# ScalarE writes a half-exchanged copy for the second kind of rotation in layer 0 of the second part

## The chip, the cores and the metric

The kernel runs on one NeuronCore of a Trainium2 chip. The metric is the time of one launch on the device, in microseconds (us). TensorE multiplies matrices into PSUM, eight banks of 128 partitions by 512 fp32 words; VectorE and ScalarE read PSUM and work on SBUF, 128 partitions wide; SyncE (SP) issues the loads of the weights. The engines run their own instruction streams in order and wait for one another on semaphores.

## The reference

The program is two blocks, run one after the other on 256 tokens of width 1024, all in fp32. The first has differential attention, a short convolution, memory attention and a mixture of experts, in two layers; the second starts from its output and adds a context of 256 tokens. What matters here is the input side of the second block's attention, in each of its two layers:

```python
def apply_rope(x, cos, sin):
    xf = x.astype(jnp.float32)
    half = HEAD_DIM // 2
    x1, x2 = xf[..., :half], xf[..., half:]
    c = cos[None, :, None, :]
    s = sin[None, :, None, :]
    return jnp.concatenate([x1 * c - x2 * s, x2 * c + x1 * s], axis=-1).astype(x.dtype)
...
def mixer_inputs(h, w_in, q_norm, k_norm, rope):
    ...
    qa = rms_norm(qa.reshape(b, l, A_Q_HEADS, HEAD_DIM), q_norm)
    ka = rms_norm(ka.reshape(b, l, A_KV_HEADS, HEAD_DIM), k_norm)
    ...
    if rope is not None:
        cos, sin = rope
        qa, ka = apply_rope(qa, cos, sin), apply_rope(ka, cos, sin)
        qc, kc = apply_rope(qc, cos, sin), apply_rope(kc, cos, sin)
    return qa, ka, va, fb, qc, kc, vc
```

A head has 64 numbers, and the rotation mixes its two halves of 32. There are two kinds of heads: global ones (`qa`, `ka`, normalised first) and windowed ones (`qc`, `kc`, not normalised). Only the tokens are rotated, not the context.

## The kernel before, in words

The second block keeps its projections with features on the partitions: `pj[:, n, 0:256]` holds chunk n, 128 features (two heads) of the 256 tokens; `pj[:, n, 256:512]` the same of the context in layer 0. Chunks 0 to 2 are the global queries and 3 the global keys, 4 the windowed keys and 5 to 7 the windowed queries, 8 and 9 the values of both kinds, 10 and 11 the input of the Fourier mix.

The order of the work is written out by hand, one function for each engine, and each engine runs its own in that order:

- **TensorE** projects chunk after chunk into two PSUM banks (0 and 1) in turn; before it writes a bank again it waits until ScalarE has read it. After chunk 4 it sums squares for the norm of the global heads, after chunk 6 it spreads the inverse roots over the partitions. After chunk 11 it begins the attention: units of one pair of heads and 128 queries, first of the global kind, then of the windowed kind. A step of that loop issues the scores of unit s, then, where they are due, the products of the Fourier mix (steps 0 and 1), the transposes of the probabilities of unit s-2 (line 1657) and the products with the values of unit s-3. The scores of the global units wait for the semaphore `s_rope`, counted up when VectorE has rotated that kind; from the third unit on scores also wait for the exponentials of the unit two before, whose banks they take.
- **ScalarE** evicts each bank into `pj` (`raw_copy`, shown in the profile as line 1723; queries are scaled by 1/8 on the way), squares chunks 0 to 3 (L2131), takes the root of their means (L2135), and after chunk 7 counts up `s_raw`. Then come chunks 8 to 11, two copies for the Fourier mix (L2159), and in the attention the exponentials of the scores (L2168) and the copies of the transposed probabilities out of PSUM (L2163). Before the first exponential it loads another table of functions (ACT_TABLE_LOAD).
- **VectorE** normalises chunks 0 to 3 (L3133) and then rotates chunks 0 to 7 in one loop: product with the cosines over 128 partitions (L3139), four products of 32 partitions each with the sines, each of which writes to the neighbouring 32 partitions (`quads`, L2205), and their sum (L3142). `sin2` already has the signs. Ahead of chunk 4 it waits for `s_raw`. After chunks 3 and 7 it makes a copy of the keys with its two heads exchanged (L3147) and counts up `s_rope`. Only after all eight chunks does it start on the attention: row maxima of the scores (L3164), sums and inverses, normalised probabilities (L3179).

All weights come through a ring of six slots in SBUF, `ring`. At this point slot 5 holds no weights but the rows of the layer norm that ended the first block (`ln_gain`, `ln_bias`, `rows_gained`), which VectorE has read before the norm of the heads; the next that is written there belongs to this layer's feed-forward.

## Time and profile before

| | us |
|---|---|
| median of 3 timed runs | 2276.39 (2276.06 to 2276.96) |
| the profiled execution | 2275.37 |
| its span | 2273.6 |
| TensorE busy | 2213.3 (97%) |
| VectorE busy | 1150.3 (51%) |
| ScalarE busy | 451.0 (20%) |
| mean granted clock of TensorE | 0.996 of full speed |

The profile is of one execution; its times run from the start of the span. The span is the time in which instructions ran, and the execution took 1.8 us more than that. Busy times say how much an engine did, not whether the end waited for it: for that the chain of the work that ended last is read, and the idle time of the engine that this chain runs on. "Releaser" is the instruction that ended an engine's wait.

### The profile page before, as it was taken

To read this page: it belongs to the slowest core of one execution; us is meant where nothing else is said; L and a number is where in the kernel's file an instruction comes from. 1 tells how busy PE (TensorE), PEld (TensorE's weight loads), DVE (VectorE), ACT (ScalarE), POOL (GpSimd) and SP (SyncE) were. 2 spreads that over 40 slices of the span, in tenths; PEclk is the share of its full clock that TensorE was granted. 3 is DMA by queue.
4 is the path that set the end of the run, shared out by engine and by line. 5 is a ranking of instruction groups with operands and counts; after the bars stand their busy time and mean duration, and the time that the engine had idled before them with its cause. 6 is when DMAs were issued, how large, how long until landed. Compare 5 with 4: busy or idle time off the path is not lost.

```text
span 2273.6 us, 24803 instructions
## 1 busy us (share of the span) xinstructions
PE 2213.3 (97%) x9837; PEld 1401.5 (62%) x9837; DVE 1150.3 (51%) x1938; ACT 451.0 (20%) x1027; POOL 3.1 (0%) x20
## 2 busy tenths in 40 slices
PE   9999999999999999999999998999999999999998
PEld 7765445544467765446444585788888888554453
DVE  3765874211137267752111247775556433577666
ACT  2002401211121014123111226420000102352110
POOL 0000000000000000000000000000000000000000
PEclk9999999999999999999999999999999999999999
DMA  8345844699984349335999902003222125303340
GB/s 348 143 185 229 363 165 167 254 423 428 427 336 148 148 174 423 144 148 208 418 429 427 418 5 112 1 1 111 75 77 86 53 101 196 137 10 148 139 176 19
DMA packets 36577, 454.71 MB, mean 200 GB/s; under 512 B 5240, under 2 KB 7146, under 8 KB 8810
## 3 DMA queue, kind: packets, MB, share of 16 engines
q1 hardware_dynamic: 33296, 449.85, 49.0%
q10 hardware_dynamic: 3162, 3.21, 0.4%
q8 instruction: 82, 1.34, 0.2%
q14 instruction: 37, 0.30, 0.0%
HBM read 452.00 MB, written 1.05 MB: 199 GB/s over the span
## 4 chain that ended last, share of the span: by engine, by line
PE 80%; DMA 8%; DVE 7%; DVEq 2%; issue 1%; ACT 1%; SPq 0%; POOLq 0%; POOL 0%; ACTq 0%
PE banks L579 77%; DMA ring<-in_w_exp_up 8%; PE banks L1657 1%; PE banks L732 1%; DVE tiny L3164 1%; DVE tiny L2497 1%; DVE ring L2948 1%; DVE arena L2511 0%; DVE arena L2205 0%; DVE ring L2242 0%; DVE arena L3179 0%; DVE arena L2216 0%; DVE banks L2494 0%; DVEq L2217 0%; PE banks L1122 0%
## 5 line engine op out<-in xcount | busy, mean ns | idle before, releaser
L579 PE MATMUL banks<-ring,arena 128*64 128x512 f32 (+2 forms) x3346 | 960.8, 545 | 15.3 <-DMA ring<-in_w_exp_up 6.2
L579 PEld LDWEIGHTS banks<-ring,arena 128*128 128x128 f32 (+1 forms) x3346 | 452.8, 166 | 492.7 <-issue 458.8
L579 PE MATMUL banks<-arena 128*128 128x128 f32 (+6 forms) x1568 | 237.9, 344 | 6.3 <-ACT arena L2168 2.7
L579 PE MATMUL banks<-X,ring 128*128 128x256 f32 x1024 | 223.6, 380 | 0.5 <-DVE arena L2450 0.5
L579 PEld LDWEIGHTS banks<-X,ring 128*128 128x128 f32 x1024 | 195.1, 191 | 29.1 <-issue 2.3
L579 PEld LDWEIGHTS banks<-arena 128*128 128x128 f32 (+2 forms) x1568 | 154.0, 174 | 64.9 <-issue 30.3
L579 PE MATMUL banks<-arena,ring 128*128 128x256 f32 (+1 forms) x736 | 178.7, 399 | 2.4 <-ACT arena L1999 2.3
L579 PEld LDWEIGHTS banks<-arena,ring 128*128 128x128 f32 x736 | 138.9, 190 | 38.7 <-issue 16.4
L2341 DVE TENSOR_TENSOR arena<-arena,banks 128x512 f32<-128x512 f32 x16 | 11.0, 687 | 279.9 <-ACT arena L1805 279.9
L579 PE MATMUL banks<-ring 128*128 128x256 f32 x616 | 137.0, 379 | 0.0
L579 PEld LDWEIGHTS banks<-ring 128*128 128x128 f32 x616 | 117.0, 190 | 16.3 <-issue 0.5
L2242 DVE TENSOR_TENSOR ring<-ring 128x2048 f32<-128x2048 f32 (+1 forms) x52 | 110.6, 2126 | 17.9 <-ACT arena L1767 12.5
L2948 DVE TENSOR_TENSOR ring<-ring 128x2048 f32<-128x2048 f32 (+2 forms) x40 | 85.3, 2132 | 31.0 <-PE banks L579 14.0
L579 PE MATMUL banks<-ring,X 128*128 128x512 f32 x192 | 85.1, 593 | 0.3 <-ACT wsums L1723 0.3
L579 PE MATMUL banks<-arena,wsums 128*128 128x256 f32 x320 | 72.3, 379 | 0.0
L579 PEld LDWEIGHTS banks<-arena,wsums 128*128 128x128 f32 x320 | 60.8, 190 | 8.3
L579 PEld LDWEIGHTS banks<-ring,X 128*128 128x128 f32 x192 | 36.2, 190 | 43.7 <-issue 43.5
L2324 DVE TENSOR_TENSOR arena<-arena,banks 128x512 f32<-128x512 f32 x64 | 43.9, 686 | 33.7 <-PE banks L579 33.7
L2344 DVE TENSOR_TENSOR arena<-arena,banks 128x512 f32<-128x512 f32 x16 | 11.0, 687 | 97.1 <-PE banks L579 97.1
L1723 ACT ACTIVATE arena<-banks 128x256 f32<-128x256 f32 (+1 forms) x56 | 24.9, 444 | 171.6 <-PE banks L579 165.1
L2448 DVE SCALAR_TENSOR_TENSOR arena<-banks,sinT 32x256 f32<-32x256 f32 x128 | 53.8, 421 | 1.7
L579 PE MATMUL banks<-ring,wsums 128*128 128x256 f32 (+1 forms) x192 | 50.1, 415 | 0.0
(358 smaller groups left out, 1908.1 us busy)
## 6 DMA issues: line engine op xcount, KB each, us to landing
ring<-in_w_in SPq DMA_DIRECT2D x38, 2048.0 KB, 12.4
ring<-in_w_exp_gate SPq DMA_DIRECT2D x32, 2048.0 KB, 13.5
ring<-in_w_exp_up SPq DMA_DIRECT2D x32, 2048.0 KB, 16.6
ring<-in_w_exp_down SPq DMA_DIRECT2D x32, 2048.0 KB, 12.1
ring<-in_w_ada SPq DMA_DIRECT2D x24, 2048.0 KB, 11.3
ring<-in_w_ffn SPq DMA_DIRECT2D x22, 2048.0 KB, 7.8
ring<-in_w_out SPq DMA_DIRECT2D x8, 2048.0 KB, 12.7
ring<-in_w_down SPq DMA_DIRECT2D x8, 1408.0 KB, 6.3
```

The source lines that it names most:

```text
L579: ins = nc.tensor.matmul(out, weights, moving, start=start, stop=stop)
L732: ins = nc.tensor.transpose(bank[b][:, i * P:i * P + P], s_, ident[:])
L1657: ins = nc.tensor.transpose(banks[:, TURNED + par, k * P:k * P + P], probs2[s % 2][:, par, k * P:k * P + P], ident[:])
L1723: done(fn(dst, take()[:, 0:n], func, scale=scale))
L2242: tt(out_, a, b, ALU.subtract)
L2324: done(tt(part_, part_, bank[(7, 4)[i % 2]][:], ALU.add))
L2341: tt(hid, sig1, bank[0][:], ALU.mult).then_inc(s_gate_read, 1)
L2344: done(tt(hid, hid, bank[1][:], ALU.mult))
L2448: ins = stt(tmp2[o], b[i, 0:T], scale, sinT[i], ALU.mult, ALU.mult)
L2497: v.tensor_reduce(tiny[:, o:o + 2], banks[:, b:b + 2, 0:n * P], AX_X, ALU.max, negate=True) .then_inc(s_max, 1)
L2948: tt(out_, a_, b_, sub)
L3164: ins = v.tensor_reduce(tiny[:, o:o + 2], banks[:, b:b + 2, 0:n * P], AX_X, ALU.max, negate=True)
```

## The change

In layer 0 alone, and for the windowed kind alone (chunks 4 to 7), ScalarE writes a second copy of each chunk into slot 5 of the ring, in which the two 32-row halves of each head have changed places: four copies of 32 partitions. For chunk 4 it makes them from `pj`, after its root, behind a drain; for chunks 5 to 7 from the PSUM bank, behind the eviction, and the bank is given back after them. VectorE then multiplies that copy by `sin2` over all 128 partitions at once, and subtracts: the signs in `sin2` belong to the source rows, and are the opposite in the rows where the copy now lies. Chunks 0 to 3 and all of layer 1 stay as they were.

```diff
--- before.py
+++ after.py
@@ -339,6 +339,7 @@
 
         ln_gain, ln_bias = ring[:, 5, 0:D], ring[:, 5, D:2 * D]
         rows_gained = ring[:, 5, 2 * D:2 * D + TC * D].rearrange("p (a d) -> p a d", a=TC)
+        swapped = ring[:, 5, 0:4 * T].rearrange("p (c t) -> p c t", c=4)
         ff_t1, ff_t2, ff_t4 = (spare(FK2 * T * i, FK2, T) for i in range(3))
         h_t1, h_t2, h_t4 = (spare(3 * FK2 * T + KH * T * i, KH, T) for i in range(3))
         down_late = 3 * FK2 * T - 2 * TILE
@@ -2129,14 +2130,28 @@
                 for n in range(4):
                     m = proj_tokens(l, n)
                     fn(squares_h[:, n, 0:m], pj[:, n, 0:m], ACT.Square).then_inc(s_square, 1)
+                def halves_swapped(n, src, scale):
+                    for q in range(4):
+                        ins = fn(swapped[32 * (q ^ 1):32 * (q ^ 1) + 32, n - 4, :], src[32 * q:32 * q + 32, :], ACT.Copy,
+                                 scale=scale)
+                    return ins
+
                 raw_copy(4)
                 act.wait_ge(s_var, C.next("var"))
                 for r0, r1, t0, t1 in head_areas(l):
                     ins = fn(head_roots[r0:r1, t0:t1], head_roots[r0:r1, t0:t1], ACT.Sqrt)
                 ins.then_inc(s_sqrt, 1)
+                if l == 0:
+                    act.drain()
+                    halves_swapped(4, pj[:, 4, 0:T], 1.0)
 
                 for n in range(5, 8):
-                    raw_copy(n)
+                    if l == 0:
+                        in_bank = take()[:, 0:T]
+                        fn(pj[:, n, 0:T], in_bank, ACT.Copy, scale=0.125)
+                        done(halves_swapped(n, in_bank, 0.125))
+                    else:
+                        raw_copy(n)
                 act.drain().then_inc(s_raw, 1)
                 if l == DEPTH - 1:
                     gain_diags(lambda i: gate_diag[i], lambda c, i: ada[:, l, (16, 40)[i] + c, 0:1])
@@ -3137,9 +3152,14 @@
                     if n == 4:
                         dve.wait_ge(s_raw, C.next("raw"))
                     tt(tmp3, pj[:, n, 0:T], cos2, ALU.mult)
-                    quads(tmp4, pj[:, n, 0:T], sin2)
-                    drain()
-                    tt(pj[:, n, 0:T], tmp3, tmp4, ALU.add)
+                    if l == 0 and n >= 4:
+                        tt(tmp4, swapped[:, n - 4, :], sin2, ALU.mult)
+                        drain()
+                        tt(pj[:, n, 0:T], tmp3, tmp4, ALU.subtract)
+                    else:
+                        quads(tmp4, pj[:, n, 0:T], sin2)
+                        drain()
+                        tt(pj[:, n, 0:T], tmp3, tmp4, ALU.add)
                     drain()
                     if n in (3, 7):
                         j = n // 4
```

ScalarE's instructions from the root of the norm to the last chunk of the projections, before (L1723 is the eviction of a chunk, L2135 the root; the row with x6 stands for chunks 5 to 10):

```order
L1723 ACTIVATE arena<-banks 128x256 [waits psum_full_for_act]
L2135 ACTIVATE arena<-arena 128x512 [waits variance_ready]
L1723 ACTIVATE arena<-banks 128x256 [waits psum_full_for_act] x6
L1723 ACTIVATE arena<-banks 128x512 [waits psum_full_for_act]
...
L2159 COPY arena<-banks 128x512 [waits psum_full_for_act] x2
L2168 ACT_TABLE_LOAD
L2168 ACTIVATE arena,tiny<-banks,tiny 128x512 [waits row_max_ready]
```

and in the change (L1724, L2142 and L2151 are the evictions and the root; L2135 is now the line of the 32-row copies):

```order
L1724 ACTIVATE arena<-banks 128x256 [waits psum_full_for_act]
L2142 ACTIVATE arena<-arena 128x512 [waits variance_ready]
L2135 ACTIVATE ring<-arena 32x256 x4
L2151 ACTIVATE arena<-banks 128x256 [waits psum_full_for_act]
L2135 ACTIVATE ring<-banks 32x256 x4
...
L1724 ACTIVATE arena<-banks 128x256 [waits psum_full_for_act] x3
```

The copies stand behind the root for chunk 4 and behind each eviction of chunks 5 to 7 (the pair of one chunk is shown once); chunks 8 to 11, the table load and the exponentials follow as before.

VectorE's instructions from the copy of the global keys, through one chunk of the windowed kind, to the attention, before:

```order
L3147 COPY arena<-arena 64x512 x2
L3139 TENSOR_TENSOR arena<-arena,memT 128x256 [waits raw_chunks_copied]
L2205 TENSOR_TENSOR arena<-arena,memT 32x256 x4
L3142 TENSOR_TENSOR arena<-arena 128x256
...
L3164 TENSOR_REDUCE tiny<-banks 128x2 [waits scores_full] x2
L3175 RECIPROCAL tiny<-tiny 128x2 [waits exp_done]
L3179 TENSOR_SCALAR arena<-arena,tiny 128x512 x2
```

and in the change:

```order
L3167 COPY arena<-arena 64x512 x2
L3154 TENSOR_TENSOR arena<-arena,memT 128x256 [waits raw_chunks_copied]
L3156 TENSOR_TENSOR arena<-ring,memT 128x256
L3158 TENSOR_TENSOR arena<-arena 128x256
...
L3184 TENSOR_REDUCE tiny<-banks 128x2 [waits scores_full] x2
L3195 RECIPROCAL tiny<-tiny 128x2 [waits exp_done]
L3199 TENSOR_SCALAR arena<-arena,tiny 128x512 x2
```

Four rows of 32 partitions have become one row of 128 that reads the ring; nothing else of VectorE's order moved. TensorE's and SP's orders are the same in both.

## Rows read from the trace of the kernel before

**Rows 1.** page, part 4: chain that ended last, by engine
```profile
PE 80%; DMA 8%; DVE 7%; DVEq 2%; issue 1%; ACT 1%; SPq 0%; POOLq 0%; POOL 0%; ACTq 0%
```

**Rows 2.** TensorE's waits from 1300 us: us in total, times, longest
```profile
PE banks L1657 <- DVE arena L3179: 5.9, 10, 1.5
PE banks L579 <- ACT arena L2168: 2.7, 1, 2.7
```

**Rows 3.** timeline, VectorE: start us, us, instructions, [idle before]
```profile
1365.27 0.43 DVE L3139 TENSOR_TENSOR arena<-arena,memT 128x256 f32<-128x256 f32 x1
1365.71 1.71 DVE L2205 TENSOR_TENSOR arena<-arena,memT 32x256 f32<-32x256 f32 x4
...
1367.99 0.43 DVE L3139 TENSOR_TENSOR arena<-arena,memT 128x256 f32<-128x256 f32 x1
...
1376.16 0.86 DVE L3147 COPY arena<-arena 64x512 f32<-64x512 f32 x2
1377.13 2.36 DVE L3164 TENSOR_REDUCE tiny<-banks 128x2 f32<-128x1024 f32 x2
```

**Rows 4.** timeline, all engines, from projections to attention
```profile
1369.47 1.13 PE L579 MATMUL banks<-arena 64*128 64x512 f32 x4 [0.26 <-ACT arena L1723]
...
1373.16 1.28 ACT L2168 ACT_TABLE_LOAD   x1
...
1373.51 3.72 PE L579 MATMUL banks<-memT,arena 128*128 128x256 f32 x16
...
1378.39 0.69 ACT L2168 ACTIVATE arena<-banks,tiny 128x512 f32<-128x512 f32 x1 [3.95 <-DVE tiny L3164]
...
1379.89 1.23 PE L579 MATMUL banks<-arena 64*128 64x256 f32 x4 [2.66 <-ACT arena L2168]
1380.11 0.88 DVE L3179 TENSOR_SCALAR arena<-arena,tiny 128x512 f32<-128x512 f32 x2
...
1381.05 1.97 PE L1657 MATMUL banks<-ident,arena 128*128 128x128 f32 x8
...
1382.95 0.75 PE L579 MATMUL banks<-arena 64*128 64x256 f32 x4
1383.06 1.01 ACT L2163 COPY arena<-banks 128x1024 f32<-128x1024 f32 x1 [1.88 <-PE banks L1657]
...
1384.21 1.07 PE L1657 MATMUL banks<-ident,arena 128*128 128x128 f32 x8 [0.51 <-ACT arena L2163]
```

**Rows 5.** stretches: length, busy per engine, granted clock, DMA share, GB/s
```profile
1379.50:1380.00 0.50, 0.11 (x2) 0.11 (x2) 0.13 (x1) 0.50 (x3) 0.00 (x0) 0.67 1.22 524
1380.00:1380.50 0.50, 0.50 (x4) 0.40 (x4) 0.42 (x2) 0.50 (x3) 0.00 (x0) 0.50 0.84 360
...
1383.00:1383.50 0.50, 0.50 (x5) 0.30 (x4) 0.23 (x1) 0.44 (x1) 0.00 (x0) 0.91 0.99 426
```

**Rows 6.** timeline, ScalarE and TensorE, during the projections
```profile
1343.23 0.63 ACT L2135 ACTIVATE arena<-arena 128x512 f32<-128x512 f32 x1 [1.42 <-DVEq L3125]
...
1346.08 0.38 ACT L1723 ACTIVATE arena<-banks 128x256 f32<-128x256 f32 x1 [2.22 <-PE banks L579]
...
1350.49 14.08 PE L579 MATMUL banks<-arena,ring 128*128 128x256 f32 x64
...
1354.25 0.38 ACT L1723 ACTIVATE arena<-banks 128x256 f32<-128x256 f32 x1 [4.34 <-PE banks L579]
```

**Rows 7.** groups by line and shape, ScalarE: busy us, mean ns, idle before
```profile
L2135 ACT ACTIVATE arena<-arena 32x256 f32<-32x256 f32 x1 | 0.4, 412 | 0.0
```

**Rows 8.** timeline, ScalarE: a later load of its table
```profile
2027.28 1.28 ACT L1736 ACT_TABLE_LOAD   x1
...
2028.57 0.20 ACT L1736 ACTIVATE tiny<-ones 128x1 f32<-128x1 f32 x1
```

**Rows 9.** chain that ended last, in order of time, after the attention
```profile
1453.49 42.31 PE banks L579 x200
...
1521.51 381.41 PE banks L579 x1758
```

## The prediction

> **What bounds the kernel now.** I read the chain of work that ended last first: 80% of it is TensorE, 7% VectorE [rows 1]. So time is won only where TensorE stands still, or runs at the lower clock. The list of TensorE's waits, cut to the second part of the program (from 1300 us), comes next [rows 2]: the longest single wait, 2.7 us and once only, is on line L2168, ScalarE's exponentials. The timeline shows where that is: the handover from projections to attention in layer 0 of the second part.
>
> The reader is to follow VectorE there [rows 3]. For each of the chunks 4 to 7 it does a product with the cosines (0.43 us), four products of 32 rows with the sines (1.71 us together), and a sum; a chunk takes from 1365.27 to 1367.99, 2.72 us. After four chunks and two copies of the swapped keys it ends at 1377.02, and the row maxima of the first attention units start at 1377.13 with no idle time marked: VectorE was late, not TensorE, whose scores for the first unit began at 1369.47 and took 1.13 us. Then [rows 4]: the exponentials start at 1378.39, and TensorE, which ended its Fourier products at 1373.51 + 3.72 = 1377.23, stands still for 2.66 us until 1379.89. The clock view adds a second cost [rows 5]: late in the gap the granted clock falls to 0.50 (1.2 GHz, the lower level; the half microsecond of the fall reads 0.67, so it fell at about 1379.7), and in the one from 1383.0, which reads 0.91, it is back at 1.00 (2.4 GHz) from about 1383.1.
>
> **The change part by part.** *VectorE.* Four chunks lose four 32-row products in 1.71 us each and gain one of 128 rows. The price of the new one is that of the cosine product, same shape, same kinds of operands, 0.43 us [rows 3]. A 32-row product costs 1.71 / 4 = 0.43 as well, so rows of partitions are free here. 4 x (1.71 - 0.43) = 5.1 us. The sum becomes a subtraction of the same shape: nothing. The maxima could start at 1377.13 - 5.1 = 1372.0, by when the scores have been there for over 1 us.
>
> *ScalarE.* It gains sixteen copies of 32 rows by 256. No row has this operation; the nearest are the 128x256 copy from a bank (0.38 us) [rows 6] and a 32x256 root in the arena (412 ns) [rows 7]. I take 0.41, so 1.6 us for each chunk, with bounds 0.2 (half of a row, if short ones overlap) and 0.8 (twice). Chunk 4's copies follow the root, which ends at 1343.86; the next projection comes to ScalarE at 1346.08, 2.2 us later: hidden; an excess would only push the next copy, whose bank is not wanted before 1350.49. For chunks 5 to 7 the PSUM bank is held 1.6 us longer. Queued behind the copies are ScalarE's next evictions, and TensorE, which alternates between two banks, is who could wait. The tightest is chunk 7: its copy ends at 1354.63, and chunk 9 wants the bank at 1350.49 + 2 x 14.08 / 4 = 1357.5, 2.9 us later. TensorE would wait from 0.72 us a copy; at 0.41 there are 1.2 us to spare, at the upper bound of 0.8 it waits 0.3 us. Chunk 5's bank is free by 1346.46 + 1.6 = 1348.1 and wanted at 1350.49. VectorE's wait for all four copies (once, ahead of chunk 4) is met at about 1354.63 + 1.6 = 1356.3, and VectorE comes there at 1365.27: 9 us of cover. The new drain before chunk 4's copies lies in the same 2.2 us. So ScalarE's part costs 0, between 0 and 0.3.
>
> *What is late next.* Maxima at 1372.0 take 1.26 us until the exponentials could start, 1373.3. But ScalarE loads the table for them from 1373.16 and for 1.28 us, so they start at 1374.44 [rows 4]; TensorE's start was 1.50 us behind them, hence 1375.94. TensorE is busy until 1377.23 anyway. The gap of 2.66 us goes whole, with 1.3 us to spare, and the rest of VectorE's 5.1 us is slack.
>
> The Trainium skill, ScalarE: Activation LUTs, section What ACT_TABLE_LOAD costs, speaks against this cover: a switch of tables costs about 2.66 us with its drain, not the load alone. The trace has a load where the next instruction was ready: it begins at 2027.28, the next activation at 2028.57, 1.29 us later [rows 8], so I keep the load alone. By the page's figure, an estimate, the exponentials would start at 1375.82 and TensorE at 1377.32, a gain 0.1 us smaller.
>
> *The clock.* The stretch at the lower clock followed the idle gap [rows 4, 5]. Without a gap I expect none. In it TensorE did third scores and first transposes: 1.23 us where the same scores at the full clock took 0.75, and 1.97 us where the next eight transposes took 1.07 [rows 4]. The chain there is scores, transposes, ScalarE's copy of them (1.01 us), the next transposes, which waited for that copy (0.51 us idle). The next transposes began at 1384.21. In the change: scores at 1377.23; transposes 1381.05 - 1379.89 - 0.48 = 0.68 later, 1377.91; the copy 1383.06 - 1381.05 - 0.90 = 1.11 later, 1379.02; the next transposes 1384.21 - 1383.06 = 1.15 later, 1380.17. That is **4.0 us** earlier: 2.66 + 0.48 + 0.90. The first transposes also need normalised probabilities: before, those ended at 1380.99, 1.10 after TensorE started those scores [rows 4]; now at 1375.94 + 1.10 = 1377.04, in time.
>
> *Does it last to the end?* After the attention the chain is TensorE without interruption for 42.31 us and later for 381.41 us [rows 9], and among TensorE's waits from 1300 us on the largest sums are on VectorE and ScalarE [rows 2], whose work here starts when TensorE's does. So 4.0 us pass through; nothing in those rows is tied to a fixed time.
>
> The profiled execution took 2275.37 us (span 2273.6 and 1.8 around it), 1.0 us less than the median of the three timed runs, 2276.39. Against its own time the sum gives 2271.4; against the median, which the measurement will be nearer to, **2272.4**. About 0.2%, 4.6 us, is what a measurement of this kernel can tell from no change, so the forecast lies within that, just short of it.
>
> **The rivals.** (a) *The gap goes, but the clock gives nothing.* In a run where the clock does not fall, the first transposes before still waited for VectorE until 1381.05, so the gain is 1381.05 - 1377.91 = 3.1 us: 2273.3. For it: a gap of 2.66 us need not lower the clock in each execution, and the profile is one. Against it: the one row there is shows the fall. The Trainium skill (TensorE: Matmul & The Clock Gate, section What's actually happening) says that the moment at which the clock changes is not tied to the kernel and varies from run to run; by that the median of several runs lies between 3.1 and 4.0; nothing in one profile can show it. Chance 0.20.
>
> (b) *VectorE's whole saving passes.* If TensorE were not really busy until 1377.23 (ends of matmuls are modelled), all 5.1 us and the 0.9 us of the transposes would come through: 6.0 us, 2270.4. Against it: the Fourier products run without a gap at the rate of the chunks before, and the table load holds the exponentials at 1374.44 besides. Chance 0.09.
>
> (c) *The change does not do what it says.* If the 128-row product from the ring costs 1.7 us and not 0.43, VectorE ends where it did: 2276.4, give or take 0.5. Against it: the cosine product of the same shape [rows 3]. Chance 0.07.
>
> (d) *Slower: ScalarE becomes the bound of the projections.* If a 32-row copy costs c, ScalarE alone is done with chunks 5 to 7 at 1346.08 + 3 x (0.38 + 4c) = 1347.2 + 12c, and chunk 9 wants the bank at 1357.5. TensorE waits 4 us, all of the gain, at c = 1.2, and the kernel is 4.6 us slower at c = 1.6: 2281. For it: no row shows such a copy, with its rows moved to other partitions. Against it: it would have to be four times the 412 ns of a 32-row root [rows 7]. Chance 0.05.
>
> **How the numbers follow.** The forecast, gap and clock both: 2272.4, chance 0.59, from 2271.6 to 2273.0 by itself (median noise of about 0.5 us and up to 0.3 for the banks). Faster by over 0.2% means below 2271.8: all of (b), 0.09, and about three in ten of the forecast's case, 0.17: 0.26. Slower by over 0.2%: (d), with a little for what I don't see, 0.05. The rest, 0.69, is within 0.2%. The range 2270.9 to 2274.2 holds the forecast and (a), and leaves out (c), (d) and most of (b), some 0.2.
>
> **What would show it.** Each step has its row in the profile of the changed kernel: the new product at 0.43 us and the chunk at 1.44 instead of 2.72; the sixteen copies at about 0.41, none with TensorE waiting behind it; the maxima at about 1372.0; the table load followed at once by the exponentials; no idle time before the third unit's scores, where 2.66 us stood; granted clock 1.00 from 1370 to 1390; the last transposes and all that follows 4 us earlier. Wrong it would be if TensorE shows a new wait on ScalarE's copies between 1346 and 1358, if the clock falls there all the same, or if another stretch at the lower clock comes up later, since the later gaps now lie elsewhere in time.

## The result: 2269.5 us, 6.6 us less, and where the profile after shows it

The changed kernel takes 2269.49 us (median of 8 runs, 2268.91 to 2270.11); the kernel before, in runs beside it, 2276.07 us (8 runs, 2274.78 to 2276.96). The ratio is 0.997, 95% interval 0.9961 to 0.9978: 6.6 us faster, 0.29%. The forecast was 2272.4, its range 2270.9 to 2274.2: the gain is larger than the range allowed.

The profiled execution took 2270.11 us with a span of 2268.4, against 2275.37 and 2273.6 before, so this pair of profiles holds 5.3 of the 6.6 us. First the page: TensorE's busy time and instructions, the chain by engine [rows 1], the queue by which instructions are loaded.

```profile
PE 2211.7 (98%) x9837; PEld 1400.3 (62%) x9837; DVE 1145.5 (50%) x1926; ACT 457.4 (20%) x1043; POOL 3.1 (0%) x20
...
q14 instruction: 36, 0.29, 0.0%
...
PE 80%; DMA 9%; DVE 7%; DVEq 2%; issue 1%; ACT 1%; SPq 0%; POOLq 0%; POOL 0%; ACTq 0%
```

VectorE has 1,926 instructions on this page where it had 1,938: the twelve products that are gone. The instruction queue q14 carries 36 packets where the page before has 37. Both come up again.

ScalarE's side, from its timeline during the projections (start us, us, instruction, count), beside [rows 6]:

```profile
1343.80 1.69 ACT L2135 ACTIVATE ring<-arena 32x256 f32<-32x256 f32 x4
...
1354.12 0.38 ACT L2151 ACTIVATE arena<-banks 128x256 f32<-128x256 f32 x1 [2.79 <-PE banks L580]
1354.51 1.53 ACT L2135 ACTIVATE ring<-banks 32x256 f32<-32x256 f32 x4
```

Four copies of 32 rows take 1.53 us out of a bank and 1.69 us out of the arena, 0.38 and 0.42 each; 0.41 was assumed. ScalarE waits 2.79 us for TensorE ahead of chunk 7, not the other way.

VectorE's timeline in chunks 4 to 7, beside [rows 3]:

```profile
1365.13 0.42 DVE L3154 TENSOR_TENSOR arena<-arena,memT 128x256 f32<-128x256 f32 x1
1365.47 0.42 DVE L3156 TENSOR_TENSOR arena<-ring,memT 128x256 f32<-128x256 f32 x1
1365.97 0.42 DVE L3158 TENSOR_TENSOR arena<-arena 128x256 f32<-128x256 f32 x1
1366.47 0.43 DVE L3154 TENSOR_TENSOR arena<-arena,memT 128x256 f32<-128x256 f32 x1
...
1371.45 1.23 DVE L3184 TENSOR_REDUCE tiny<-banks 128x2 f32<-128x1024 f32 x1
```

The new product takes 0.42 us and a chunk 1.34 (1365.13 to 1366.47), against 2.72. The row maxima start at 1371.45, 5.68 us before those of [rows 3]; 0.14 of that VectorE has already when the rotation starts (1365.13 against 1365.27), so the rotation itself is 5.54 us shorter.

Then the handover, all engines, beside [rows 4]:

```profile
1373.02 1.28 ACT L2183 ACT_TABLE_LOAD   x1
1373.37 3.72 PE L580 MATMUL banks<-memT,arena 128*128 128x256 f32 x16
...
1374.32 0.69 ACT L2183 ACTIVATE arena<-banks,tiny 128x512 f32<-128x512 f32 x1
...
1377.02 0.70 PE L580 MATMUL banks<-arena 64*128 64x256 f32 x4
...
1377.65 1.09 PE L1658 MATMUL banks<-ident,arena 128*128 128x128 f32 x8
...
1378.79 1.01 ACT L2178 COPY arena<-banks 128x1024 f32<-128x1024 f32 x1 [1.68 <-PE banks L1658]
...
1379.94 1.06 PE L1658 MATMUL banks<-ident,arena 128*128 128x128 f32 x8 [0.56 <-ACT arena L2178]
```

The 2.66 us wait ahead of the third pair's scores is gone. From the start of the sixteen Fourier products to the second transposes it is 1379.94 - 1373.37 = 6.57 us, where it was 1384.21 - 1373.51 = 10.70 [rows 4]: 4.13 us less, the 4.0 of the forecast. The clock stays up (stretch: length, busy time per engine, granted clock, DMA share, GB/s), beside [rows 5]:

```profile
1378.00:1380.00 2.00, 1.44 (x12) 0.90 (x11) 1.92 (x5) 1.22 (x2) 0.00 (x0) 1.00 0.96 410
1380.00:1382.00 2.00, 2.00 (x26) 1.66 (x26) 0.90 (x4) 1.68 (x6) 0.00 (x0) 1.00 0.98 410
```

So the place that the prediction named did what it should, and the time still came out 2.9 us lower. What is missing lies elsewhere. TensorE has 9,837 products in both kernels, in the same order; numbered by their starts, five marks cut the execution from the 5,440th on into stretches (us, worked out from the starts). The first one holds the handover, the fifth is what follows TensorE's last product. Two further profiles of each kernel, from the experiments, stand with them, since two stretches are not the same in each execution:

```
                  5,440th to  to 9,101st  to 9,271st  to the last  to the end
                  5,991st     (layer 1's  (end of its product      of the span
                  (handover)  attention)  attention)
before            121.20      623.55      33.69       217.47       10.66
before, 2nd       120.31      623.58      33.76       217.48       10.66
before, 3rd       121.19      623.56      33.72       217.49       10.66
after             117.05      623.19      33.10       217.97       10.12
after, 2nd        117.05      623.20      32.02       217.97       10.12
after, 3rd        117.06      623.22      32.02       217.97       10.12
mean difference    -3.85       -0.36       -1.34       +0.49        -0.54
```

The sum of the means is -5.60 us. Only the first column is the handover. The others are stretches in which the code did not change, and three of the four repeat within 0.05 us for each kernel. That is what the experiments are about.

The part ahead of the first mark, the same code in every kernel here, is 0.35 us shorter in the mean of the three changed profiles, but it varies far more than that: in the fourteen profiles of this case it took 1266.94 to 1267.73 us where TensorE's clock was at the lower level for 6.8 us of it, 1267.41 to 1268.99 where for 10.2, and 1269.69 and 1270.50 where for 13.7. So those 0.35 us are not the change's.

### The profile page after: what moved, and what is told of

The parts are those of the page before. It is cut to its first block, busy times and chain, and to the rows that moved or that the text cites. A ratio compares the mean times of both kernels' runs of the same rounds, so it can differ in the third digit from the quotient of the medians.

```text
span 2268.4 us, 24808 instructions
## 1 busy us (share of the span) xinstructions
PE 2211.7 (98%) x9837; PEld 1400.3 (62%) x9837; DVE 1145.5 (50%) x1926; ACT 457.4 (20%) x1043; POOL 3.1 (0%) x20
## 3 DMA queue, kind: packets, MB, share of 16 engines
q8 instruction: 82, 1.34, 0.2%
## 4 chain that ended last, share of the span: by engine, by line
PE 80%; DMA 9%; DVE 7%; DVEq 2%; issue 1%; ACT 1%; SPq 0%; POOLq 0%; POOL 0%; ACTq 0%
PE banks L580 77%; DMA ring<-in_w_exp_up 9%; PE banks L1658 1%; PE banks L733 1%; DVE ring L2963 1%; DVE tiny L3184 1%; DVE tiny L2512 1%; DVE arena L2526 0%; DVE arena L3199 0%; DVE ring L2257 0%; DVE arena L2231 0%; DVE banks L2509 0%; DVEq L2232 0%; PE banks L1123 0%; DVEq L2525 0%
## 5 line engine op out<-in xcount | busy, mean ns | idle before, releaser
L1724 ACT ACTIVATE arena<-banks 128x256 f32<-128x256 f32 (+1 forms) x53 | 23.7, 448 | 160.4 <-PE banks L580 153.9
```

Of the source, the lines that this page charges most:

```text
L1724: done(fn(dst, take()[:, 0:n], func, scale=scale))
```

## The experiments

Theory A is the prediction's: the handover is all of it. Theory B: there is a second gain outside the handover, bound to VectorE's time or to the number of its instructions. As first put, B named no mechanism; it took its form (VectorE stands still after a fixed count of instructions) from the profiles of the first four runs below (up to the eleven filling products).

**The changed kernel again.**

> The changed kernel once more, beside the kernel before on one chip. Theory A (the handover is all: gap 2.7 us, clock and transposes 0.9, some 0.4 us at single places later): 4 to 5.3 us under before, and the 6.6 us of the first comparison was in part the spread of executions. Theory B (a second gain of about 2.5 us lies outside the handover): 6.0 to 7.0 us under before. The new profile, laid beside the first one of this kernel, shows by how much two executions of one kernel differ and where.

2270.2 us (8 runs), the kernel before beside it 2276.75; ratio 0.9974, interval 0.9964 to 0.9985. The gain, 6.5 us, is the size of the first one, within the range of B and above that of A. Its stretches are the line "after, 2nd".

**The copies alone.** VectorE keeps its four products of 32 rows:

```diff
-                    if l == 0 and n >= 4:
-                        tt(tmp4, swapped[:, n - 4, :], sin2, ALU.mult)
-                        drain()
-                        tt(pj[:, n, 0:T], tmp3, tmp4, ALU.subtract)
-                    else:
-                        quads(tmp4, pj[:, n, 0:T], sin2)
-                        drain()
-                        tt(pj[:, n, 0:T], tmp3, tmp4, ALU.add)
+                    quads(tmp4, pj[:, n, 0:T], sin2)
+                    drain()
+                    tt(pj[:, n, 0:T], tmp3, tmp4, ALU.add)
```

> ScalarE writes its sixteen copies, but VectorE goes on with the four 32-row products of each chunk and does not read the copies. Both theories: the copies cost nothing, 2276 us, within 0.5 of before. If the copies themselves moved something (the banks held longer, ScalarE's evictions later), the difference to before shows it: above 2276.5 they cost, below 2275.5 they bring something that has nothing to do with VectorE.

2275.81 us, ratio 0.9996, interval 0.9987 to 1.0005. The copies cost nothing that can be measured. TensorE's timeline at the handover:

```profile
1374.17 3.72 PE L580 MATMUL banks<-memT,arena 128*128 128x256 f32 x16
1380.55 0.70 PE L580 MATMUL banks<-arena 64*128 64x256 f32 x4 [2.66 <-ACT arena L2183]
1381.71 1.10 PE L1658 MATMUL banks<-ident,arena 128*128 128x128 f32 x8 [0.46 <-DVE arena L3194]
```

The 2.66 us wait is there, and yet the scores behind it take 0.70 and the transposes 1.10 us: in this execution the clock did not fall.

**VectorE as late as before, the change kept.** Three extra products of 32 rows in each chunk, into memory that nothing reads:

```diff
                         tt(tmp4, swapped[:, n - 4, :], sin2, ALU.mult)
+                        for q in range(3):
+                            tt(spare_rows[32 * q:32 * q + 32], pj[32 * q:32 * q + 32, n, 0:T], sin2[32 * q:32 * q + 32], ALU.mult)
```

> The change, with three more 32-row products for each of chunks 4 to 7 whose result nobody reads: VectorE is as late as before (about 5.1 us later than in the change) and issues as many instructions as before; ScalarE's copies stay. Theory A: back at 2276, within 0.7 of before, with the gap of 2.6 us and the fall of the clock in the profile. Theory B with its second gain tied to VectorE's time or to the number of its instructions: also 2276. If the second gain comes from anything else in the change: 2273 to 2274.

2275.97 us, ratio 0.9995, interval 0.9986 to 1.0004: of the gain 0.8 us is left, inside the interval. TensorE's timeline:

```profile
1376.94 3.72 PE L581 MATMUL banks<-memT,arena 128*128 128x256 f32 x16
1382.49 0.70 PE L581 MATMUL banks<-arena 64*128 64x256 f32 x4 [1.83 <-ACT arena L2184]
```

But the wait is 1.83 us, not 2.66, since a chunk takes 2.52 us this way and not 2.72; the clock does not fall behind it in this profile, and the handover stretch is 119.49 us, only 2.44 more than the changed kernel's. The other four stretches are those of the kernel before: 623.57, 33.72, 217.48, 10.65. A kernel with the change in it, but with VectorE's old number of instructions, behaves like the kernel before in code that none of them touches. That speaks for B; as VectorE's time comes back here too, all but 0.8 us, it does not yet part the number from the time.

**Filling the wait.** Products of 128x256 on TensorE, into a bank that is free, ahead of the third pair's scores in the kernel before; 11 of them in the first run, 5 in the second:

```diff
+                        if l == 0 and s == 2:
+                            free(7)
+                            for _ in range(11):
+                                nc.tensor.matmul(bank[7][:, 0:T], ident[:], dftL[:, 0, :], start=True, stop=True)
```

> The kernel before, with eleven matrix products of 128x256 into a free bank that nobody reads, put where TensorE stood still for 2.66 us ahead of the third unit's scores (about 0.23 us each, 2.5 us in all). The gap stays, but the clock should not fall. My steps: the first transposes still wait for VectorE and then take 1.07 instead of 1.97 us, so 0.9 us under before, 2275.2. If the clock is worth more than I took, 2 to 3 us under before: 2273 to 2274. If it is worth nothing: 2276.

2276.72 us, ratio 0.9998, interval 0.9989 to 1.0007. Each such product is two instructions, so the filling took 4.91 us and not half of it:

```profile
1378.23 4.91 PE L1629 MATMUL banks<-memT,ident 128*128 128x256 f32 x22
```

It overran the wait by 2.25 us. The clock does not fall there, but the handover stretch is 121.81 us, longer than the kernel before's, so this time does not show what the clock is worth, and the 2275.2 us expected for it did not come. The second try:

> The kernel before with 5 products of 128x256 on TensorE in the 2.66 us in which it waits for the third pair (11 of them had taken 4.91 us, 2.25 more than the wait): about 2.2 us of the wait are filled, and nothing else is moved. By the prediction's clock term the fall of the clock at the handover (0.90 us) is gone and the time is 2275.8 us; if the fall is not bound to this wait, the time stays at 2276.7 us. Theory B expects VectorE's stillstands where the kernel before has them.

2275.7 us, ratio 0.9998, interval 0.9989 to 1.0007, beside 2276.42.

```profile
1378.98 2.32 PE L1629 MATMUL banks<-memT,ident 128*128 128x256 f32 x10
1381.80 0.70 PE L579 MATMUL banks<-arena 64*128 64x256 f32 x4 [0.50 <-ACT arena L2172]
```

Its handover stretch is 120.31 us, what the kernel before has when its clock does not fall. The time points the way the clock term does, by 0.7 us, inside an interval of 4 us: by the time alone, what the clock is worth on average is not settled. The granted clock of the timed executions says more: 0.9957 on average over the 11 of this kernel, 0.9953 over 43 of the kernel before beside them. That is some 2.2 us less at the lower level, an estimate: about two thirds of the stretch from 1379.7 to 1383.1 that the profile before has at half clock. So the fall at the handover came in about two of three executions of the kernel before, if nothing else moved.

**The kernel before, twice more.**

> The kernel before, unchanged, as a run of its own. Every theory: the time of the kernel before, 2276.7 us within 0.7. Theory A (the handover is all) says nothing of VectorE's standing still. Theory B (VectorE stands still for about 0.36 us after a fixed count of its instructions, at 1414, 1519, 1710, 1964, 2018, 2178 and 2269 us of the profile of before) expects the stillstands at the same instructions again. The clock: if its fall at the handover belongs to the wait there, this profile has a stretch at half clock within 1375 to 1390 us; if it varies from execution to execution, it may be missing, as it is in the profile of the kernel that has the copies alone.

2276.33 us, ratio 1.0002, interval 0.9993 to 1.0011. TensorE's timeline and the clock at the handover:

```profile
1374.13 3.72 PE L579 MATMUL banks<-memT,arena 128*128 128x256 f32 x16
1380.52 0.70 PE L579 MATMUL banks<-arena 64*128 64x256 f32 x4 [2.66 <-ACT arena L2168]
1381.68 1.09 PE L1657 MATMUL banks<-ident,arena 128*128 128x128 f32 x8 [0.46 <-DVE arena L3179]
1382.70 0.70 PE L579 MATMUL banks<-arena 64*128 64x256 f32 x4
1383.96 1.06 PE L1657 MATMUL banks<-ident,arena 128*128 128x128 f32 x8 [0.56 <-DVE arena L3179]
```

```profile
1380.00:1382.00 2.00, 1.02 (x7) 0.63 (x8) 1.54 (x5) 1.80 (x6) 0.00 (x0) 1.00 0.98 418
```

> One more profile of the kernel before: does the clock fall at the handover (one profile of it has the fall at 1379.7 us, one has not)? Either way the 2.66 us wait ahead of the third pair's scores is there, and VectorE stands still at the same instructions; with the fall the stretch from the front to the end of layer 0's attention is 0.9 us longer than without.

One execution, 2277.15 us. Its clock in the same place:

```profile
1382.00:1384.00 2.00, 1.82 (x10) 1.20 (x7) 2.00 (x5) 0.92 (x4) 0.00 (x0) 0.50 1.00 426
```

Same program, same 2.66 us of waiting, and the clock is at 1.00 in one execution and at 0.50 in the other. From the Fourier products to the second transposes it is 1383.96 - 1374.13 = 9.83 us without the fall, 10.70 with it [rows 4]. The change is worth 9.83 - 6.57 = 3.26 us there without the fall and 4.13 with it. Of four profiles with the wait at its full 2.66 us (these three and the copies alone), two show the fall.

**Moving the count of VectorE's instructions.** The stretches outside the handover led to rows of VectorE with idle time that ends in "issue": it waited for nothing that the profile shows. The kernel before, at a place far behind the handover, VectorE and TensorE (line 2881 there is 2896 after):

```profile
1519.39 0.42 DVE L2881 TENSOR_TENSOR ring<-arena 128x256 f32<-128x256 f32 x1 [0.55 <-issue]
...
1520.40 0.70 PE L579 MATMUL banks<-ring,arena 128*128 128x256 f32 x2 [0.78 <-DVEq L2884]
```

The same two instructions in the changed kernel:

```profile
1514.74 0.42 DVE L2896 TENSOR_TENSOR ring<-arena 128x256 f32<-128x256 f32 x1 [0.18 <-issue]
...
1515.75 0.70 PE L580 MATMUL banks<-ring,arena 128*128 128x256 f32 x2 [0.41 <-DVEq L2899]
```

VectorE stands still for 0.37 us more before, and TensorE waits 0.37 us more. Counted from VectorE's last instruction (drains counted, semaphore events not), this is number 1,004 of 3,002. Other such places before are numbers 756, 507, 379, 130 and 5: about 125 instructions apart, or twice that. In the changed kernel, with 2,990, none of these stands still, and numbers 992, 745, 367 and 118 do, eleven or twelve further on each (at 992 and 745 it is a drain behind a long product that starts some 0.36 us late, which costs nothing). Counted from the first instruction they are the same places in both: 1,999, 2,247 (2,246 after), 2,624 and 2,873; number 5 is the 2,998th, and the changed kernel has no 2,998th. The list is the same in all profiles of one kernel; it goes with the count and not with the instruction. So twelve cheap products, put where VectorE of the changed kernel is idle behind the handover (2.43 us ahead of 1444.50), should bring the old places back:

```diff
+                    if l == 0 and s == len(units) + 1:
+                        for i in range(12):
+                            tt(spare_rows[0:32, 8 * i:8 * i + 8], sin2[0:32, 0:8], sin2[0:32, 0:8], ALU.mult)
```

> The changed kernel with 12 products of 32 x 8 on VectorE in its 2.43 us idle stretch at 1442 to 1444 us, behind the handover: from there on VectorE's instructions have the same count before them as in the kernel before. Theory A: no change from the changed kernel, 2270.2 us. Theory B: the stillstands of 0.36 us come back to the instructions where the kernel before has them (the 1004th, the 379th and the 5th from VectorE's last, lines 2881, 3164 and 2989 of the kernel before), each of them on the path: 3 x 0.36 = 1.1 us, so 2271.3 us, and the handover itself stays as in the changed kernel.

2272.39 us (11 runs), ratio 0.9983, interval 0.9974 to 0.9992. The rows at the two instructions:

```profile
1515.60 0.43 DVE L2897 TENSOR_TENSOR ring<-arena 128x256 f32<-128x256 f32 x1 [0.56 <-issue]
...
1516.61 0.70 PE L581 MATMUL banks<-ring,arena 128*128 128x256 f32 x2 [0.78 <-DVEq L2900]
...
2017.69 1.11 PE L1659 MATMUL banks<-ident,arena 128*128 128x128 f32 x8 [2.15 <-ACT tiny L2189]
...
2265.13 0.17 DVE L3005 RECIPROCAL rstd<-rstd 128x1 f32<-128x1 f32 x1 [0.49 <-issue]
```

Its stretches are 117.06, 623.57, 33.71, 217.49, 10.66: the handover of the changed kernel, and everything behind it as before, to 0.05 us. At number 5, just ahead of the end, the kernel before and the changed kernel have:

```profile
2268.86 0.16 DVE L2989 RECIPROCAL rstd<-rstd 128x1 f32<-128x1 f32 x1 [0.49 <-issue]
...
2263.76 0.17 DVE L3004 RECIPROCAL rstd<-rstd 128x1 f32<-128x1 f32 x1
```

At number 379 the kernel before has these rows, and the changed kernel the one behind them, in layer 1's attention:

```profile
2018.11 1.22 DVE L3164 TENSOR_REDUCE tiny<-banks 128x2 f32<-128x1024 f32 x1 [0.43 <-issue]
...
2021.47 1.97 PE L1657 MATMUL banks<-ident,arena 128*128 128x128 f32 x8 [2.15 <-ACT tiny L2173]
```

```profile
2016.48 1.09 PE L1658 MATMUL banks<-ident,arena 128*128 128x128 f32 x8 [1.80 <-ACT tiny L2188]
```

TensorE's wait there is 2.15 us with VectorE's stillstand ahead of it and 1.80 without. A as it stood falls. The expected 2271.3 us did not come: the time is 1.1 us longer. B's 3 x 0.36 us was short of one thing: the changed kernel has a stillstand of its own on the path (number 118, at 2179.4 us, +0.49 in the fourth stretch), and twelve more instructions take that away as they bring the three back. By the stretches the twelve cost 0.36 + 0.35 + 0.54 - 0.49 = 0.8 us, and up to 1.3 more in the third stretch, where this profile has a fall of the clock.

**Two instructions instead of twelve.** If that is so, a smaller shift should take the stillstand at number 118 off the path and leave the others where they cost nothing. Same edit with `range(2)`:

> The changed kernel with 2 products of 32 x 8 on VectorE in its idle stretch at 1442 to 1444 us (the run with 12 of them had brought the stillstands back to where the kernel before has them). Theory A (handover alone): nothing changes against the changed kernel. Theory B (a stillstand of 0.36 us after a fixed count of VectorE's instructions): every later stillstand comes two instructions earlier. The one at VectorE's 118th instruction from the last (a drain at 2179.4 us in the changed kernel, on the path to TensorE's products at 2186.5 us, which are 0.49 us later against what stands ahead of them than in the kernel before) moves to the 120th, which waits 1.92 us for TensorE anyway; the others stay beside a long operation or a wait. So the span from TensorE's products behind layer 1's attention to its last one is 217.5 us, as in the kernel before, and not 217.97, and the kernel is 0.4 to 0.5 us faster than the changed one.

2269.63 us (7 runs), ratio 0.9971, interval 0.9959 to 0.9982; the changed kernel beside it 2271.0. TensorE's timeline in the changed kernel, and in this one:

```profile
2184.16 1.89 PE L580 MATMUL banks<-ring,arena 128*128 128x256 f32 x8
2186.47 8.02 PE L580 MATMUL banks<-ring,arena 128*128 128x256 f32 x30 [0.41 <-DVEq L2964]
```

```profile
2184.19 9.84 PE L581 MATMUL banks<-ring,arena 128*128 128x256 f32 x38
```

The wait of 0.41 us is gone, the fourth stretch is 217.48 us instead of 217.97, and the other four are 117.06, 623.20, 32.02 and 10.12, as in the changed kernel. Two instructions that compute nothing, added, make it 0.49 us faster by its profile; the difference of the medians, 1.4 us, agrees in sign and is too small for these runs to measure.

**The product without the copies.** VectorE multiplies the unexchanged chunk:

```diff
-                        tt(tmp4, swapped[:, n - 4, :], sin2, ALU.mult)
+                        tt(tmp4, pj[:, n, 0:T], sin2, ALU.mult)
```

and ScalarE's sixteen copies and its drain are left out.

> The changed kernel without ScalarE's copies: VectorE multiplies the unexchanged chunk over 128 partitions at once, so the rotation of chunks 4 to 7 in layer 0 leaves out the exchange. Both theories: VectorE's work and count of instructions are those of the changed kernel, so the time is the changed kernel's, 2270.2 us within 0.7, with the third pair's scores at once behind the projections. If the copies cost something after all (ScalarE late at the banks or at the exponentials), this kernel is faster by that: up to 0.3 us by the prediction.

2271.49 us (10 runs), ratio 0.9979, interval 0.9969 to 0.9988. Its handover stretch is 117.05 us, as with the copies, and TensorE does not wait for the third pair:

```profile
1376.12 3.72 PE L579 MATMUL banks<-memT,arena 128*128 128x256 f32 x16
1379.77 0.70 PE L579 MATMUL banks<-arena 64*128 64x256 f32 x4
```

The median is 1.3 us above the 2270.2 expected, more than the 0.7 allowed for. Its second, fourth and fifth stretch are the changed kernel's (623.20, 217.98, 10.11); the third, 33.34, has a fall of the clock. So ScalarE's part is free at the handover in both directions: with the copies alone, and with the product alone.

**How much of VectorE's gain is slack.** Two extra products of 32 rows for each chunk, the edit of the three above with `range(2)`:

> The changed kernel with two extra products of 32 rows in each of the four chunks, into memory that nothing reads: VectorE ends the rotation 8 x 0.39 = 3.1 us later than in the changed kernel. VectorE's gain in the change is 5.68 us by its maxima and 3.27 us of it came through to TensorE in executions in which the clock did not fall there, so about 2.4 us were slack. Theory A and B: the third pair's scores come 0.7 to 0.9 us later than in the changed kernel, where three extra products (4.7 us) had cost 2.43. If every us of VectorE came through (the rival of the prediction), 3.1 us. Theory B: the stillstands lie 8 instructions before those of the changed kernel, a third pattern.

2272.18 us (11 runs), ratio 0.9982, interval 0.9973 to 0.9991. TensorE's timeline:

```profile
1374.82 3.72 PE L581 MATMUL banks<-memT,arena 128*128 128x256 f32 x16
1378.66 0.70 PE L581 MATMUL banks<-arena 64*128 64x256 f32 x4
1379.82 1.09 PE L1659 MATMUL banks<-ident,arena 128*128 128x128 f32 x8 [0.46 <-DVE arena L3202]
1380.85 0.70 PE L581 MATMUL banks<-arena 64*128 64x256 f32 x4
1382.11 1.06 PE L1659 MATMUL banks<-ident,arena 128*128 128x128 f32 x8 [0.56 <-DVE arena L3202]
```

From the Fourier products to the second transposes it is 7.29 us, 0.72 more than in the changed kernel; the scores themselves come only 0.19 us later, less than expected, and the rest is the transposes' wait for VectorE. From the start of the rotation to the row maxima VectorE takes 9.32 us, 3.00 more than the changed kernel's 6.32, and 0.72 of it came through: 2.28 us of slack. The other two runs give the same: the three extra products make VectorE 4.72 us later and the handover 2.44 longer, 2.28 apart; the kernel before is 5.54 us later and, without the fall of the clock, 3.26 longer, 2.28 apart. So not all of VectorE's gain passes, which the rival of the prediction would have had.

Its other stretches are 623.35, 32.01, 217.84 and 11.08 us, neither the kernel before's nor the changed kernel's. Its stillstands are at numbers 1,000 and 126, eight on from 992 and 118, and others at 877, 250 and 1 come into sight: the third pattern that B expects of eight instructions more.

**The changed kernel a third time.**

> The changed kernel once more, beside the two above on one chip. Theory A: 2276.4 less the handover's 3.3 us (4.1 where the clock falls there), 2272.3 to 2273.1 us. Theory B: less the stillstands too (three of 0.36 us go and one of 0.49 us comes), 2271.4 to 2272.6 us; two calls had 2270.2 and 2271.5 us. All stillstands at the same instructions as in both profiles of it so far.

2271.0 us (10 runs), ratio 0.9978, interval 0.9968 to 0.9987, the kernel before beside it 2276.68: 5.7 us. The time is below both ranges, by 0.4 us that of B (2271.4 to 2272.6) and by 1.3 that of A (2272.3 to 2273.1). What parts the two are the stretches ("after, 3rd").

## Why the prediction missed, step by step

*The handover* came as forecast but for the clock, which follows below. The product at 0.42 (0.43 predicted), the copies at 0.38 to 0.42 (0.41), maxima at 1371.45 (1372.0; the chunk fell to 1.34 us and not 1.44, since the new product starts 0.34 us behind the start of the cosine product, where the first of the four had started 0.44 behind it), no wait behind the copies, the 2.66 us gone whole. Of VectorE's 5.54 us, 3.26 came through without the clock, and 2.28 were slack.

*The table load* hid as argued. It begins at 1373.02 and the exponentials at 1374.32, 1.30 us later, as in [rows 8]. The Trainium skill's 2.66 us for a switch (ScalarE: Activation LUTs, What ACT_TABLE_LOAD costs) would have put them at 1375.68, an estimate; the trace does not agree with it here.

*The clock*, 0.90 us, has the right size when it falls: 10.70 - 9.83 = 0.87. The choice was wrong in kind: it does not come in each execution of the kernel. Rival (a) stood for the execution without it, and both happen. The Trainium skill (TensorE: Matmul & The Clock Gate, What's actually happening) says that the moment varies from run to run; two falls in four profiles agree. On average the term is about two thirds of its size, 0.6 us, by two falls in the three profiles of the kernel before and by the granted clock of the run with five filling products.

*"So 4.0 us pass through; nothing in those rows is tied to a fixed time"*: this is the step that failed. Four microseconds did pass through, 3.85 on average, but they were not all. The changed kernel has twelve fewer VectorE instructions, and a stillstand of about 0.36 us comes after a fixed count of them. In the kernel before three of these lay on the path: numbers 1,004 (0.36 in the second stretch), 379 (0.35, TensorE's wait of 2.15 against 1.80) and 5 (0.54 in the fifth, at the last normalisation). In the changed kernel those three are off the path and one is on it, 0.49 in the fourth. Net, 0.36 + 0.35 + 0.54 - 0.49 = 0.76 us. The step looked for a new wait by its cause in the data flow, and took code that was not changed for code whose time would not change.

*Layer 1's attention* holds the next part. Behind its wait the clock fell in all three profiles of the kernel before and in one of three of the changed kernel; a fall costs 33.10 - 32.02 = 1.08 us there. In the kernel before, and in the second profile of the changed one:

```profile
2022.00:2024.00 2.00, 2.00 (x13) 1.67 (x13) 0.80 (x2) 0.53 (x1) 0.00 (x0) 0.50 0.00 0
...
2018.00:2020.00 2.00, 1.83 (x24) 1.62 (x24) 0.89 (x3) 1.01 (x1) 0.00 (x0) 1.00 0.02 4
```

The profile that the prediction was made from has this fall, and the prediction does not count with it. Of kernels with the old count seven profiles of eight have it, of the others two of six. The timed executions bear the profiles out: the mean granted clock is 0.9951 in 95 of the kernel before and 0.9964 in 26 of the changed kernel. That is some 5.8 us less at the lower level, an estimate over the whole span, its end with no product left included; the three profiles of each differ by 5.6. Whether the 0.35 us longer wait makes the fall in layer 1 more likely is not shown: the eleven filling products have the old count and 0.9964, the product alone has the new one and 0.9959.

Together: 3.26 for the wait and the transposes, 0.76 for the stillstands, and 0.6 and 0.7 on average for the two falls of the clock make 5.3 us, with some 0.3 left over against the sum of the means (in the third stretch, where the fall does not begin at the same product each time). The part ahead of the first mark brings the difference of the profiles to 5.95 us. The timed gains were 6.6, 6.5 and 5.7 us, 6.3 on average. So of the 2.6 us by which the first comparison exceeded the 4.0 (2.9 against the forecast's own base), the experiments show 0.76; about 1 us is layer 1's clock, whose cause stays open, and the rest lies within what executions of one kernel differ by.

*The rivals.* (b), all of VectorE's saving, gave 2270.4, nearer to the result than the forecast; but its mechanism is not what happened, as the run with two extra products shows. (c) and (d) fell with the product at 0.42 us and with copies behind which nobody waits. That (b) came nearest is luck: 0.76 us of stillstands and the falls of the clock filled the place of slack that did not pass. (At 1.6 us a copy (d)'s own formula gives 8.9 - 4.0 = 4.9 us slower, not 4.6; nothing hangs on it.)

*The base.* The prediction set its sum against the median of three runs, 2276.39. The medians of the kernel before in the four comparisons were 2276.07 to 2276.75: that was sound.

## What to carry to other kernels

A step that takes instructions away from VectorE, or adds some, shifts everything later on it against the places at which it stands still to "issue"; whether other engines have such places no run here tried. Where VectorE is now and then the last on the path, list those places before and after, and see which of them TensorE waits behind: here that was worth 0.8 us of a 6 us change, and two instructions that compute nothing used won 0.49 us by it, in the profile. And a fall of the clock in one profile is a sample: take a second profile of the same kernel before it goes into a sum as a fixed term.

## What the runs showed that was not expected

VectorE's stillstands. They take 0.35 to 0.37 us beyond the usual distance of the instructions, come about 125 recorded instructions apart or twice that, and are the same in every profile of one program: the three of the kernel before, and those of others with its count, agree in the numbers of the instructions. Two instructions more move each by two, twelve more bring back the old places. Where such a place falls on an instruction that waits anyway, or on a drain beside a long operation, it costs nothing. The trace's DMA records of the instruction queue q14 have packets of 8,192 bytes behind them, mostly by 0.7 us, but not always (us):

```
                      instruction no.  starts    packet of q14
before                1,004            1519.39   1520.05
before                  379            2018.11   2018.78
before                  130            2177.88   2178.54
before                    5            2268.86   2268.94
after                   992            1518.63   1519.30
after                   367            2017.05   2017.72
after                   118            2179.43   2183.64
twelve more           1,004            1515.60   1516.47
twelve more             379            2014.34   2015.01
```

That points to the loading of VectorE's own instructions. Numbers 5 and 118 do not fit it well, nor do the packets on the pages decide it: three profiles of the changed kernel have 36, 37 and 36, those of the kernel before 37 each. No run took the loading itself away, so it is a reading of the records and not shown.
